# Expert rows summed into their tokens by one-hot matmuls on chip, in place of indirect adding stores

### What is the reference?

```python
D_MODEL = 1024; SEQ = 512; N_EXPERTS = 32; TOP_K = 4; D_FF_EXPERT = D_MODEL

def moe_ffn(h, w_router, b_router, w_gate_up, b_gate_up, w_down, b_down):
    t = h.reshape(N, D)                                    # N = 512 tokens
    logits = t @ w_router + b_router
    top_val, top_idx = lax.top_k(logits, TOP_K)
    gate = jax.nn.softmax(top_val, axis=-1)
    ...                                                    # rows sorted by expert, in blocks
    def expert_block(args):
        xb, e = args
        gu = xb @ w_gate_up[e] + b_gate_up[e]              # (1024, 2048) weights
        g, u = gu[:, :D_FF_EXPERT], gu[:, D_FF_EXPERT:]
        g = jnp.minimum(g, SWIGLU_LIMIT)
        u = jnp.clip(u, -SWIGLU_LIMIT, SWIGLU_LIMIT)
        a = (u + 1.0) * (g * jax.nn.sigmoid(SWIGLU_ALPHA * g))
        return a @ w_down[e] + b_down[e]                   # (1024, 1024) weights
    yb = lax.map(expert_block, (xin, blk_expert)).reshape(cap, D)
    y = jax.ops.segment_sum(yb * row_w[:, None], row_tok, num_segments=N + 1)[:N]
    return y.reshape(B, S, D)

# x = x + mixers(RMSNorm(x));  h2 = RMSNorm(x);  return x + moe_ffn(h2, ...)
```

### What was edited?

The adding stores, the half-row views and their index arithmetic go. Each item's scaled result stays on chip as a high part (`y_hi`, rounded to the split-float type F32R by ScalarE) and a low part (`y_lo`, the rest, by VectorE). GpSimd makes one-hot tables `put_*` (row by token, 128x512) from the rows' token numbers. Once per pair TensorE multiplies table by rows for each of four blocks of 128 tokens: three tables, two parts and two halves of the width, 12 matmuls a block. The two halves sit on partitions 0 to 63 and 64 to 127, so each matmul uses 64 rows of the array and the two halves use different rows and different banks (3 and 4). These four batches stand inside `gate_up` of the even item, after weight chunks 1, 3, 5 and 6; VectorE adds each sum to `x_tok`. The last (odd) item has its own sums, in eight banks. `x_tok` is stored to `out` once, at the end, in four stores of 512 KB; the store before the loop goes. The gather takes whole rows, at most 96, in one transfer; `turn_rows` is eight transposes for each item and stands behind `turn_gate_up`; `down(0)` of the last pair stands ahead of the last `gate_up`.

```diff
@@ sync @@
+            for c in range(NB):
+                sp.wait_ge(sums_added, n_pairs * 4 + (c + 6))
+                sp.dma_start(out[0, c * P:(c + 1) * P, :], x_tok[:, c, :]).then_inc(out_done, 16)
+            sp.wait_ge(out_done, 16 * NB)
@@ gpsimd @@
-            def add_rows(i, pair=None):
...
-                g.indirect_dma_start(out=out_rows[:, :],
-                                     out_offset=bass.IndirectOffsetOnAxis(ap=idx_s[:, 0:1], axis=0),
-                                     in_=y_a[:, :], in_offset=None, compute_op=ALU.add).then_inc(added, 16)
-                if not small:
-                    g.indirect_dma_start(out=out_rows[:, :],
-                                         out_offset=bass.IndirectOffsetOnAxis(ap=idx_s[0:HD, 1:2], axis=0),
-                                         in_=y_b[:, :], in_offset=None, compute_op=ALU.add).then_inc(added, 16)
...
+            def gather(i):
+
+                n = 2 * GROUP if i % 2 else SLOTS
+                g.indirect_dma_start(out=xg[0:n, :], out_offset=None, in_=h2_dram[:, :],
+                                     in_offset=bass.IndirectOffsetOnAxis(ap=idx_g[0:n, 0:1], axis=0)).then_inc(xg_in, 16)
+
+            def put(table, n):
+
+                g.tensor_scalar(table[:, :], token_of[:, :], put_row[:, n:n + 1], None, ALU.is_equal).then_inc(put_ready, 1)
...
             with pool.Fori(0, n_pairs) as pair:
...
+                gather(1)
+                pool.wait_ge(sums_ps, pair * 4 + 4)
+                g.tensor_copy(put_row[:, 0:1], row_all[:, bass.ds(pair * 2 + 1, 1), 0:1].rearrange("p a n -> p (a n)"))
+                g.tensor_copy(put_row[:, 1:3], row_all[:, bass.ds(pair * 2 + 2, 1), :].rearrange("p a n -> p (a n)")).then_inc(row_copied, 1)
...
+                put(put_odd, 0)
+                put(put_even, 1)
+                put(put_even_b, 2)
...
+                gather(2)
@@ scalar: weigh @@
-                if i % 2 == 0:
-                    sc.activation(y_odd[:, :], ps[HD:P, 5, :], ACT.Identity,
-                                  scale=gate_all[HD:P, col, 1:2].rearrange("p a n -> p (a n)")).then_inc(y_odd_ready, 1)
-                sc.activation(y_a[:, :], ps[:, 4, :], ACT.Identity,
-                              scale=gate_all[:, col, 0:1].rearrange("p a n -> p (a n)")).then_inc(ya_ready, 1)
-
-            for c in range(NB):
-                act.wait_ge(bdn_out, 2 * c + 2)
-                act.dma_start(out[0, c * P:(c + 1) * P, :], x_tok[:, c, :]).then_inc(acc_set[c], 16)
+                for a in (0,) if i % 2 else (0, 1):
+                    ins = sc.activation(y_hi[i % 2 * 2 + a][:, :], ps[:, 5 - a, :], ACT.Identity,
+                                        scale=gate_all[:, col, a:a + 1].rearrange("p a n -> p (a n)"))
+                ins.then_inc(y_high, 1)
@@ vector @@
+            def keep_low(i, pair=None):
...
+                    ins = v.scalar_tensor_tensor(out=y_lo[n][:, :], in0=ps[:, 5 - a, :],
+                                                 scalar=gate_all[:, col, a:a + 1].rearrange("p a n -> p (a n)"),
+                                                 in1=y_hi[n][:, :].bitcast(F32), op0=ALU.mult, op1=ALU.subtract)
+                ins.then_inc(y_kept, 1)
+
+            def add_sums(c, n, banks=SUM_BANKS):
+
+                dve.wait_ge(sums_ps, n)
+                v.tensor_tensor(x_tok[:, c, :].rearrange("p (h n) -> p h n", h=2), x_tok[:, c, :].rearrange("p (h n) -> p h n", h=2),
+                                ps[:, banks, :], ALU.add).then_inc(sums_added, 1)
...
+            keep_low(0, n_pairs)
+            for c in range(NB):
+                add_sums(c, n_pairs * 4 + (c + 1))
             e = dve.value_load(experts[0:1, bass.ds(n_pairs * 2 + 1, 1)], min_val=0, max_val=E - 1)
             activate(1, e, n_pairs)
-            weigh_odd(0, n_pairs)
+            keep_low(1, n_pairs)
+            for c in range(NB):
+                dve.wait_ge(sums_added, n_pairs * 4 + (c + 2))
+                add_sums(c, n_pairs * 4 + (c + 5), LAST_BANKS[c])
@@ tensor @@
             def turn_rows(i, pair=None):
-                pe.wait_ge(xg_in, counted(48, 16 * lists_before(i + 1), pair))
+
+                pe.wait_ge(xg_in, counted(32, 16 * i + 16, pair))
                 if i > 0:
                     pe.wait_ge(xT_ready, counted(2, i, pair))
...
+                n = groups(i) * GROUP
+                for k in range(KD):
+                    dst = xT_a[:, k, 0:n] if k < 5 else xT_b[:, k - 5, 0:n]
+                    ins = pe.transpose(dst, xg[0:n, every_second(k)], ident[0:n, 0:n])
+                ins.then_inc(x_raw, 1)
+
+            def sums(parts, c, n, banks=SUM_BANKS):
+
+                pe.wait_ge(sums_added, n)
+                for at, (table, y) in enumerate(parts):
+                    for half in (y_hi[y], y_lo[y]):
+                        for h in (0, 1):
+                            rows = slice(h * HD, (h + 1) * HD)
+                            ins = pe.matmul(ps[:, banks, :][:, h], table[rows, c * P:(c + 1) * P], half[rows, :],
+                                            start=(at == 0 and half is y_hi[y]),
+                                            stop=(at == len(parts) - 1 and half is y_lo[y]))
+                return ins
+
+            def pair_sums(c, pair):
+
+                if c == 0:
+                    pe.wait_ge(y_kept, pair * 2 + 2)
+                    pe.wait_ge(put_ready, pair * 3 + 3)
+                ins = sums(((put_odd, 2), (put_even, 0), (put_even_b, 1)), c, pair * 4 + (c + 1))
+                ins.then_inc(sums_ps, 1)
@@ tensor: gate_up @@
+                    if (i == 2 or last) and k in SUM_STEPS:
+                        pair_sums(SUM_STEPS.index(k), pair)
@@ tensor: the loop and its end @@
                 for i in (1, 2):
                     gate_up(i, pair)
                     lists(i + 2, pair)
+                    turn_gate_up(i, pair)
                     turn_rows(i + 1, pair)
-                    turn_gate_up(i, pair)
                     down(i - 1, pair)
-            gate_up(1, n_pairs)
+            down(0, n_pairs)
+            gate_up(1, n_pairs, last=True)
             turn_gate_up(1, n_pairs)
-            down(0, n_pairs)
             down(1, n_pairs)
+            pe.wait_ge(y_kept, n_pairs * 2 + 3)
+            pe.wait_ge(put_ready, n_pairs * 3 + 4)
+            for c in range(NB):
+                sums(((put_odd, 2),), c, n_pairs * 4 + 5, LAST_BANKS[c]).then_inc(sums_ps, 1)
```

More of the change, by code:

```diff
@@ L179, in hybrid_block @@
         r2.rewind()
-        xg_a = r2.put("xg_a", [P, D // 2])
-        xg_b = r2.put("xg_b", [HD, D // 2])
+        xg = r2.put("xg", [SLOTS, D])
         xT = r2.put("xT", [P, KD, SLOTS])
         aT = r2.put("aT", [P, KD, SLOTS])
[L184 to L188, removed]
+        y_at = r2.at
+        y_hi = [r2.put(f"y_hi{n}", [P, D // 2], F32R) for n in range(3)]
+        y_lo = [r2.put(f"y_lo{n}", [P, D // 2], F32R) for n in range(3)]
+        y_end = r2.at
         sel = r2.put("sel", [P, NB, 2, P], BF16)
-        slot_of = r2.put("slot_of", [P, 2, P])
-        slot_i = r2.put("slot_i", [P, 2, P], I32)
         c_hi = work.put("c_hi", [P, T], F32R)
@@ L275, in hybrid_block @@
         r_ex = in_place_of("den", "r_ex", [P, NB, E])
+        put_even, put_even_b = in_place_of("upto", "put_even", [P, T], F32R), in_place_of("c_rows", "put_even_b", [P, T], F32R)
+        put_odd = in_place_of("w_rt", "put_odd", [P, T], F32R)
+        token_of = in_place_of("lgT", "token_of", [P, T])
+        row_tab = r2.put("row_tab", [P, NB, E, 5], BF16)
+        row_now = r2.put("row_now", [P, NB, 5], BF16)
+        slot_tab = r2.put("slot_tab", [P, NB, E])
+        experts = r2.put("experts", [1, ITEMS], I32)
+        pairs = r2.put("pairs", [1, 1], I32)
+        idx_g = r2.put("idx_g", [SLOTS, 1], I32)
+        row_f = r2.put("row_f", [P, 2])
+        put_row = r2.put("put_row", [P, 3])
+        row_all = r2.put("row_all", [P, ITEMS, 2])
+        slot_of = r2.put("slot_of", [P, 2, P])
+        assert r2.at <= r2.start + 28 * K, r2.at - r2.start
+        r2.at = y_at
         top8 = r2.put("top8", [P, NB, 8])
@@ L307, in hybrid_block @@
         pairs_f = r2.put("pairs_f", [1, 1])
[L308 to L314, removed]
+        assert r2.at <= y_end
         r2.rewind(28 * K)
@@ L323, in hybrid_block @@
         act_s = r1.put("act_s", [P, KD, SLOTS])
+        gate_all = r1.put("gate_all", [P, ITEMS, 2])
         ps = ctx.enter_context(nc.psum_tensor("ps", [P, 8, 512], F32))
-        xT_a = ps[:, 6, :].rearrange("p (k s) -> p k s", k=KD)
-        xT_b = ps[:, 7, 0:256].rearrange("p (k s) -> p k s", k=KD)
-        list_v = ps[:, 3, 0:10].rearrange("p (a n) -> p a n", a=2)
+        SUM_STEPS = (1, 3, 5, 6)
+        SUM_BANKS = slice(3, 5)
+        LAST_BANKS = (slice(0, 2), slice(2, 4), slice(6, 8), slice(4, 6))
+        xT_a = ps[:, 6, 0:5 * SLOTS].rearrange("p (k s) -> p k s", k=5)
+        xT_b = ps[:, 7, 0:3 * SLOTS].rearrange("p (k s) -> p k s", k=3)
```

(142 more changed lines are left out.)

55 lines of the change are left out of this document (15 added, 40 removed).

### What did one profiled run look like?

One profiled execution on the slowest core, in us unless ns is written; L12 is line 12 of the kernel. 1 busy time (PEld: TensorE's weight loads), 2 busy tenths in 40 slices (PEclk: granted clock), 3 DMA queues, 4 the chain that ended last, 5 costly groups with the idle time before them and its releaser, 6 DMA issues.

```text
span 1455.3 us, 26680 instructions
## 1 busy us (share of the span) xinstructions
PE 1340.6 (92%) x10902; PEld 656.1 (45%) x10905; DVE 461.8 (32%) x1112; ACT 270.3 (19%) x476; POOL 162.1 (11%) x247
## 2 busy tenths in 40 slices
PE   6999999999989999989898898989899898989986
PEld 5888878888943333323232232323223232323321
DVE  5113745666263232222222222232222223222211
ACT  4224535542221110011010000101000010110001
POOL 2001300000010111111111111111111111101111
PEclk9999999999999999999999999999999999999998
DMA  6232220003679999999999999999999999999993
GB/s 189 89 114 85 89 87 1 2 30 112 250 307 384 413 413 408 414 411 415 417 410 422 402 420 413 417 413 413 418 405 417 410 415 414 416 413 405 420 404 113
DMA packets 65398, 458.14 MB, mean 315 GB/s; under 512 B 9648, under 2 KB 27088, under 8 KB 40752
## 3 DMA queue, kind: packets, MB, share of 16 engines
q1 hardware_dynamic: 55328, 433.86, 72.7%
q0 software_dynamic: 9344, 21.37, 6.0%
q10 hardware_dynamic: 688, 2.38, 0.4%
HBM read 442.91 MB, written 14.68 MB: 314 GB/s over the span
## 4 chain that ended last, share of the span: by engine, by line
PE 70%; DMA 27%; ACT 1%; DVE 1%; issue 1%; POOL 0%; SPq 0%; POOLq 0%; ACTq 0%; DVEq 0%
PE ps L1663 28%; DMA gu_tail<-in_w_gate_up_dram 14%; DMA gu_head<-in_w_gate_up_dram 11%; PE ps L1702 8%; PE ps L1710 4%; PE ps L1375 3%; PE ps L1377 3%; PE ps L1376 3%; PE ps L1512 2%; PE ps L1401 2%; PE ps L1400 2%; PE ps L1399 2%; PE ps L1690 1%; PE ps L1366 1%; PE ps L1368 1%; PE ps L1367 1%
## 5 line engine op out<-in xcount | busy, mean ns | idle before, releaser
L1663 PE MATMUL ps<-gu_head,xT 128*32 128x512 f32 x3840 | 434.4, 605 | 66.4 <-DMA gu_head<-in_w_gate_up_dram 64.5
L1663 PEld LDWEIGHTS ps<-gu_head,xT 128*32 128x32 f32 x3840 | 122.1, 111 | 371.8 <-issue 271.6
L1190 DVE TENSOR_REDUCE row_f<-ps 128x2 f32<-128x4 f32 (+1 forms) x33 | 5.3, 161 | 506.8 <-PE ps L1627 506.7
L831 ACT COPY gu_tok<-ps 128x512 f32<-128x512 f32 x80 | 46.8, 585 | 600.9 <-PE ps L1663 600.9
L1663 PE MATMUL ps<-gu_tail,xT 128*32 128x512 f32 x1280 | 145.0, 598 | 12.9 <-DMA gu_tail<-in_w_gate_up_dram 12.9
L1702 PE MATMUL ps<-dn_even,aT 128*32 128x512 f32 x1024 | 116.1, 594 | 0.0
L1702 PE MATMUL ps<-dn_odd,aT 128*32 128x512 f32 x1024 | 113.2, 594 | 1.9 <-DVE y_b L1233 1.9
L621 POOL DMA_INDIRECT xg_a<-h_dram,idx_g x33 | 33.3, 1008 | 565.3 <-PE ps L1640 277.7
L884 DVE TENSOR_TENSOR st_l<-st_w,st_h 128x2048 fp32r<-128x2048 f32 x25 | 57.3, 2292 | 112.8 <-ACT st_h L693 112.8
L1663 PEld LDWEIGHTS ps<-gu_tail,xT 128*32 128x32 f32 x1280 | 40.7, 111 | 113.2 <-issue 85.4
L1226 DVE SCALAR_TENSOR_TENSOR aT<-act_u,act_g 128x768 f32<-128x768 f32 (+1 forms) x32 | 26.4, 826 | 159.0 <-PE ps L1710 119.3
(11 more groups left out here) (343 smaller groups left out, 1630.2 us busy)
## 6 DMA issues: line engine op xcount, KB each, us to landing
gu_head<-in_w_gate_up_dram SPq DMA_DIRECT2D x96, 2048.0 KB
gu_tail<-in_w_gate_up_dram SPq DMA_DIRECT2D x32, 2048.0 KB
dn_even<-in_w_down_dram SPq DMA_DIRECT2D x32, 2048.0 KB, 25.0
dn_odd<-in_w_down_dram SPq DMA_DIRECT2D x32, 2048.0 KB, 25.4
st_w<-in_w_in_dram SPq DMA_DIRECT2D x17, 1024.0 KB, 5.4
st_w<-in_w_out_dram SPq DMA_DIRECT2D x4, 1024.0 KB, 5.2
x_tok<-in_x_dram SPq DMA_DIRECT2D x4, 512.0 KB, 5.9
st_w<-in_w_o_swa_dram SPq DMA_DIRECT2D x4, 512.0 KB, 3.5
```

What stands on the lines that cost most here:

```text
L1663: ins = pe.matmul(ps[j * GROUP:(j + 1) * GROUP, n, :], xT[:, k, n * GROUP:(n + 1) * GROUP], gu_chunk(k)[:, j * 512:(j + 1) * 512], start=( ...
```

### What were the times without the change?

| | |
|---|---|
| median of 3 runs | 1459.67 us (1456.83 to 1462.71) |
| profiled execution, own time | 1457.28 us |
| span in the profile | 1455.3 us |
| PE busy | 1340.6 us (92%) |
| DVE, ACT, POOL busy | 461.8, 270.3, 162.1 us |
| DMA moved | 458.14 MB, mean 315 GB/s |
| idle of PE before L1663 (gate_up), gu_head / gu_tail | 66.4 / 12.9 us, nearly all ended by the weight's DMA |
| chain that ended last | PE 70%, DMA 27% |

### What did the forecast say?

The prediction took TensorE as the new limit at 63.4 us a pair: from 460 us, 15 pairs reach 1411 us, then some 40 us for the last item and about 10 us behind it give 1461 us; predicted 1460 us, range 1442 to 1486.

### Faster or slower?

Run time went up by 1.7%.

The kernel after the change takes 1483.32 us (median of 4 runs, 1481.17 to 1485.39), the kernel before 1459.14 us (4 runs). The ratio is 1.0167, with a 95% interval of 1.0149 to 1.0184: it is slower by 1.7%.

The account below looks back on a forecast made before the run.

Parts of the forecast that it names:

- the likeliest case of the forecast (0.41): Whole kernel: its time stays the same as before the change, chance 0.41.
- the case given 0.32: Whole kernel: it becomes slower than before the change, chance 0.32.
- TensorE becomes the limit, with a period hardly under that of before.: Expert loop: TensorE needs 56.0 + 7.4 = 63.4 us a pair, hardly under the 64 us of before.
- The two row halves run at once.: Pair sums on TensorE: 48 added matmuls run as 24 x 0.226 = 5.4 us a pair.
- TensorE's own need of before: Expert loop before the change: a pair's 524 records take TensorE 56.0 us when it never waits.
- The sums with the switches of tile shape: TensorE, each pair: 5.4 us for the sums and 0.9 us for changing between tile shapes eight times.
- More transposes: TensorE, each pair: more transposes add 0.6 us.
- dips of the clock: TensorE, each pair: dips of the clock add 0.5 us.
- The start and the end were taken as hardly changed.: Loop ends: second item starts at 460 us; last item with sums some 40 us, scaling, sums and stores about 10 us.
- 4% off lets a pair's transfers fit into 61 to 62 us.: DMA queues: removing the adding stores takes an estimated 4% off; fewer transfers alone would bring the kernel near 1420 us.
- the row halves do not overlap: Rival on the pair sums: they cost 10.9 us a pair and the kernel takes about 1545 us; no chance of its own.
- the switches cost nothing: Rival on tile-shape changes: they are free and the halves pack well, about 1445 us; no chance of its own.

### Why was the prediction nearly right, and where it was low?

The forecast was 1460 us with a range of 1442 to 1486 us; 1483.3 us was measured, 23 us above the forecast. The kernel is slower by 1.7%, and the interval leaves no doubt of the sign. Taken at a limit of 2%, below which two kernels count as the same, this is the likeliest case of the forecast (0.41); taken by its sign, it is the case given 0.32. The mechanism was right, several sizes were low, and they were low in the same direction. No step of the forecast leads to the upper end of 1486 us, so that it held by 3 us is in part luck.

**The main cause.** The one-hot matmuls cost TensorE 6.9 us a pair, and all that they could fill was its wait for weights. Before, a pair needed 56.7 us of TensorE and 64.0 us of transfers; after, it needs 64.03 us of TensorE, and with the pairs' matmuls left out the transfers set 63.0 us. The steady pair moved from one limit to another of the same height. With the pairs' one-hot matmuls left out the kernel took 1445.7 us, with half of them 1454.3 us, with all 1483.3 us, and with all and the two row halves made to follow one another 1573.6 us. The loss comes from the parts where TensorE was already the limit before: of the 28.2 us by which the span grew, 8.7 us came in the first pair (1.9 of them from a lower clock, below) and 12.2 us in the next fourteen, where the pairs of 56.7, 60.8 and 62.7 us now take 64.03 as well. The start took 2.6 us and the end 4.7 us.

**"TensorE becomes the limit, with a period hardly under that of before."** Right, and the strongest step: 63.4 us were forecast, 64.03 us measured, and TensorE no longer waited for a weight once.

**"The two row halves run at once."** Right: a slot of two matmuls takes 0.232 us, and 0.46 us when both halves are put on the same 64 rows. The Trainium skill, "TensorEngine Tiling (Array Packing)", section "Tiling Modes", says that different tiles can load weights and multiply in parallel; these runs agree, with a factor of 2.0.

**The terms of the period that were mis-sized.** The period was 0.6 us too low, which over 15 pairs is 9 us. TensorE's own need of before was put at 56.0 us, because a window of that length showed the 524 records of a pair. Read from one pair's list matmuls to the next pair's, 507.91 to 564.56 us, the same 524 records take 56.65 us. A window also counts records that only reach into it: one of 56.73 us shows 532. The sums with the switches of tile shape were put at 6.3 us and cost 6.9 us. Of this, 24 slots of 0.232 us are 5.6 us, and the other 1.3 us a pair is what stands for the switches, where the forecast had 0.9 us, a figure that it drew from no row. More transposes were put at 0.6 us; the pair without the sums took 57.1 us, so they and the changed order cost some 0.45 us. The 0.5 us for dips of the clock was not needed: with TensorE always busy the granted clock stayed at 1.00 in ten pairs. On the switches, the Trainium skill, "TensorEngine Tiling (Array Packing)", section "Tiling Modes", states that "Changing tiling mode (not just tile) drains the TensorE". The rows agree in kind, though they don't show a drain as such: each batch has 1.73 us of cost for 6 x 0.232 = 1.39 us of slots.

**The start and the end were taken as hardly changed.** This step failed for 13 us, beside the 9 us of the period. At the start some 5 us were missing. The second item's `gate_up` was put at 460 us and began at 463.05, and its first 128 matmul records took 15.8 us, where 13.9 us was their time before. Its first 96 records, before and then after, and a window after (stretch, length, busy us and records of each engine, granted clock, DMA share, GB/s):

```profile
460.45 10.51 PE L1663 MATMUL ps<-gu_head,xT 128*32 128x512 f32 x96 [1.86 <-DVE act_u L1215]
463.05 12.43 PE L1700 MATMUL ps<-gu_head,xT 128*32 128x512 f32 x96 [0.94 <-DVE act_u L1213]
463.00:475.00 12.00, 11.95 (x96) 3.35 (x100) 4.19 (x9) 0.84 (x1) 4.65 (x4) 0.83 0.65 229
```

After the change TensorE waited 1.07 us for VectorE ahead of 458.5 us. Between 460.4 and 463 us, where it waited another 0.94 us, its granted clock was 0.50, the lower of its two levels (1.2 and 2.4 GHz), and from 463 to 475 us it was 0.83 on average. In the kernel before, it was 1.00 in both stretches. The other 8 us came at the end, where 50 us were forecast from the end of the last pair and 58 us measured: 47 us up to the last down product's end, where 40 us were forecast, and 11 us behind it, where about 10 us were. `down` of the even item now stands ahead of the last `gate_up`. So it waits 2.13 us for VectorE itself, and nothing covers the activation of the last rows. The end of the timeline after the change, and its clock:

```profile
1427.72 3.64 PE L1742 MATMUL ps<-dn_even,aT 128*32 128x512 f32 x32 [2.13 <-DVE y_lo L1233]
...
1463.76 8.70 PE L1742 MATMUL ps<-dn_odd,aT 128*32 128x512 f32 x64 [3.43 <-DVE aT L1224]
1472.63 0.69 ACT L851 ACTIVATE y_hi<-ps,gate_all 128x512 fp32r<-128x512 f32 x1 [10.38 <-PE ps L1742]
1473.46 0.75 DVE L1233 SCALAR_TENSOR_TENSOR y_lo<-ps,gate_all,y_hi 128x512 fp32r<-128x512 f32 x1 [9.76 <-ACT y_hi L851]
1474.53 0.50 PE L1667 MATMUL ps<-y_hi,put_odd 64*128 64x512 f32 x2 [2.07 <-DVE y_lo L1233]
...
1475.30 4.62 DVE L1241 TENSOR_TENSOR x_tok<-x_tok,ps 128x1024 f32<-128x1024 f32 x4 [1.08 <-PE ps L1667]
...
1476.55 3.73 SPq L548 DMA_DIRECT2D out_dram<-x_tok  x4
```

```profile
1463.70:1472.50 8.80, 8.70 (x64) 2.11 (x64) 0.01 (x1) 0.00 (x0) 0.00 (x0) 0.81 0.01 2
```

TensorE waits 3.43 us for the activation and then takes 8.70 us, at a granted clock of 0.81, for 64 records that took 7.07 us at 1.00 before. Then the scaling, VectorE's four adds and the stores follow one after another. From the end of the last down product to the end of the kernel it is 11.0 us now and was 11.8 us before with the final adding stores, so next to nothing came back here. Against before, the end grew by 4.7 us: the last pair's sums (6.9 us), the two waits (5.6 us) and the low clock (1.6 us) came in, and 8.5 us of waits of TensorE and 0.8 us behind the last product went. This is read from the two traces; no run put the old order of the end back.

**"4% off lets a pair's transfers fit into 61 to 62 us."** Half right. With the stores alone left out of the kernel before, a pair took 61.06 us and the kernel 1409.8 us, where near 1420 us was forecast for it. In the new kernel with the pairs' matmuls left out a pair took 63.0 us: the transfers lost part of the gain again. Some 0.7 us of it is the place of the gathered rows, since with the odd items' rows on partitions 64 to 127 a pair took 62.25 us (one run); the rest stays open. This did not set the measured time, as TensorE needed 64.03 us anyway.

**The rivals.** That the row halves do not overlap (1545 us by the forecast) did not happen; made to happen, it gave 1573.6 us, which is 90 us above the changed kernel where the forecast had 85 us between the two cases. That the switches cost nothing (about 1445 us) did not happen either: 1.3 us a pair stand beside the slots.

### What carries over to other kernels?

Where two limits lie close, moving work from the one to the other gains at most the distance between them, and it loses wherever the receiving engine was already the limit. Price the loop's first iterations and its tail apart from the steady ones. Take an engine's need per iteration from the distance of one instruction to its next occurrence in a stretch without waits, not from counts of records. Before paying 6.9 us of TensorE for 2.9 us of DMA, try the cheaper half: with only the high parts in the sums the kernel came to 1454.3 us, 0.2% faster than before, at a loss of low-order digits. When the order at the end of a loop changes, look at what covered each wait there.

### What did the runs show of the hardware?

- Two split-float matmuls of 64 rows and 512 columns, on partitions 0 to 63 and 64 to 127 and into different banks, take 0.232 us together, where one of 128 rows takes 0.226 us; on the same rows the two take 0.46 us.
- Leaving out the indirect stores that add, 0.655 MB a pair, shortened a pair that waits for transfers by 2.9 us; at the 414 GB/s of that kernel these bytes would take 1.6 us.
- Where gathered rows land counts: 64 rows of 4 KB on partitions 64 to 127 in place of 0 to 63, beside 96 rows on 0 to 95, raised the rate from 410 to 415 GB/s and shortened the pair by 0.7 us (one run each, on the same chip). The Trainium skill, "DMA: Bandwidth & Descriptors", section "The descriptor swizzle", has the DMA engines 0 to 7 write partitions 0 to 63 and 8 to 15 the others in a transfer to 128 partitions; the direction agrees, but no run here shows the load of single DMA engines.
- A DMA share of 0.99 does not say that the transfers set the pace: the changed kernel had it at 403 GB/s, with TensorE never waiting for a weight.
- The granted clock was below 1.00 behind waits at the two ends of the expert loop (0.50 and then 0.83 at its start, 0.81 for the last down product) and 1.00 in the ten pairs in which TensorE never waited; the last down product took 8.70 us for what takes 7.07 us at 1.00.
